# Opening of an eight-core hybrid-encoder kernel: spatial weights cast into place by one queue, bias products inside the first gMLP supertile, first transfers issued ahead of the role branch, new instruction orders

### Which function is being tuned?

```python
mod = silu(c) @ w_ada + b_ada                       # shift, scale, gate
h = rms_norm(x, g_pre) * (1 + scale) + shift
z, xbc, dt_raw, u, v, gt = split(h @ w_in)          # D_IN_PROJ = 5648 columns
xbc, conv_new = causal_conv(xbc, conv_prev, conv_w, conv_b)
y, ssm_new = ssd_scan(...)                          # Mamba-2, 16 heads x 64, state 128
ssd_out = (y + d_skip * xs) * silu(z)
v_n = layer_norm(v, g_v, beta_v)
# w_s: 8 groups of 128x128, lower triangular; b_s its bias
gmlp_out = silu(gt) * u * (w_s @ v_n + b_s)
out = x + gate * rms_norm(concat(ssd_out, gmlp_out) @ w_out, g_post)
```

### Which lines change?

The head's eight "ws" steps no longer stand ahead of the projections: a new order OPEN holds them between the steps of supertile 0 and of the start of supertile 1; the tail's order START likewise holds steps of its first gMLP supertiles. `add` takes a step only once, so later orders skip what OPEN or START has placed. The spatial weights and gvB go straight into their bf16 tiles through GpSimd's queue, and VectorE masks in place. The order of that queue becomes wv, the second pair of rows, wg half 0, gvB, wu half 0, the spatial weights, wg half 1, wu half 1, wx in the head. The second pair of rows has tiles of its own. The first transfers are issued by SyncE before the branch into roles. All orders but the tail's second part are permuted, those of the sample supertile (SAM0, SAM1), LAST, FIN0 and FIN1 among them. In the tail only its first supertile still uses the bank psO for the x projection, not the first two.

```diff
+ORDERS["head"]["OPEN"] = """
+v.0.0 v.0.1 u.0.0 rv.M.1 vs.0.0 sq.M.1 vn.0.0 g.0.0 ge.0.0 vs.0.1 g.0.1 u.0.1 ge.0.1 tr.M.1.0 ue.0.0 ws.0.0 ev.M.1.0
+xs.M.1 ge.0.2 tr.M.1.1 g.0.2 ev.M.1.1 g.0.3 ws.1.0 vn.0.1 ws.0.1 ue.0.1 ws.0.2 ws.0.3 u.0.2 ue.0.2 ws.1.1 ge.0.3
+ws.1.2 g.1.0 vs.1.0 ue.0.3 vn.1.0 me.0.0 v.1.0 u.0.3 mx.0.0 ge.1.0
+""".split()
...
 ORDERS["head"]["SAM0"] = """
-tp.0 xb.0 lx xa.0 sl.0 tb bt o.0 tx o.1 em.0 mc xb.1 xa.1 tp.1 hc cb o.2 sg.0 ew.0 mz shd o.3 sg.1 ew.1 zs ms.0 hu.0
-tp.2 xb.2 ms.1 hu.1 xa.2 ms.2 hu.2 em.1 z.0 ms.3 hu.3 oe ye.0 ym.0 ze.0 gg m2 z.1 ze.1 ye.1 ym.1 sl.1 sl.2 gl
+tp.0 xb.0 em.0 xa.0 bt o.0 tx sl.0 o.1 lx tb hc tp.1 xb.1 mc o.2 cb zs sg.0 o.3 xa.1 mz hu.0 shd xb.2 sg.1 ew.0 ms.0
+gg ms.1 xa.2 ew.1 ze.0 tp.2 hu.1 sl.1 m2 z.0 ze.1 ms.2 ms.3 hu.2 sl.2 hu.3 gl z.1 ye.0 ym.0 ym.1 em.1 oe ye.1
...
-    plan = []
+    plan, placed = [], set()
...
-        if ok:
+        if ok and step not in placed:
+            placed.add(step)
             plan.append(step)
...
-        for k in range(2):
-            for w in range(4):
-                add(k or sm, "ws", k, w)
+        for token in orders["OPEN"]:
+            kind, rest = entry(token)
+            add(True, kind, *rest)
...
-        wsst2 = [wsst, gate5[:].rearrange("p (g m) -> p g m", g=8)]
+        x_of_2 = [b_[1][:].rearrange("p k m -> p (k m)").bitcast(F32) for b_ in (hM, bufC)]
...
-                load_x(*loads[0])
-                e.dma_start(out=cmF[:], in_=cmask_d.rearrange("c p m -> p c m")).then_inc(d_cm, 16)
-                for blk in range(2, 8):
-                    if blk >= 4:
-                        e.wait_ge(ada_mm, blk - 3)
+                for blk in range(4, 8):
+                    e.wait_ge(ada_mm, blk - 3)
                     e.dma_start(out=ada[blk % 4][:].rearrange("p k m -> p (k m)"), in_=w_ada[blk]).then_inc(d_ada[blk % 4], 16)
-
-                    if blk == 7:
-                        load_x(*loads[1])
-                        e.wait_ge(mod_ready, 1)
-                        e.dma_start(out=rowsA[0:NV, :], in_=bada_g).then_inc(d_rows, 16)
-                        e.dma_start(out=rowsB[0:NV, :, :], in_=gpost5.rearrange("j (g m) -> j g m", m=128)).then_inc(d_rows, 16)
-                        e.dma_start(out=rowsB[33:34, :, :], in_=bs_d[sm]).then_inc(d_rows, 16)
-                        e.dma_start(out=rowsA[32:34, :], in_=brow_d).then_inc(d_rows, 16)
-                        if sm:
-                            e.dma_start(out=wsst2[0][:], in_=wsT_d[1]).then_inc(d_ws, 16)
-                        e.dma_start(out=wsst2[1], in_=wsT_d[0]).then_inc(d_ws, 16)
-                        if not sm:
-                            e.dma_start(out=wsst[:].rearrange("p g m -> p (g m)"), in_=gvB_d).then_inc(d_gv, 16)
+                e.dma_start(out=rowsA[0:NV, :], in_=bada_g).then_inc(d_rows, 16)
+                e.dma_start(out=rowsB[0:NV, :, :], in_=gpost5.rearrange("j (g m) -> j g m", m=128)).then_inc(d_rows, 16)
+                e.dma_start(out=rowsB[33:34, :, :], in_=bs_d[sm]).then_inc(d_rows, 16)
+                e.dma_start(out=rowsA[32:34, :], in_=brow_d).then_inc(d_rows, 16)
+                load_x(*loads[2])
...
-                    elif step == ("ws", 0, 1):
-                        e.wait_ge(ws_masked, 1)
-                        e.dma_start(out=wsst[:].rearrange("p g m -> p (g m)"), in_=gvB_d).then_inc(d_gv, 16)
...
-                def load_x_proj():
-                    load_block(wx, 0, B_X, d_wx[0])
-                    if nf:
-                        e.wait_ge(ada_mm, 6)
-                    load_block(wx, 1, B_X + 1, d_wx[1])
-                    load_block(wx, 2, B_X + 2, d_wx[2])
-
                 def load_weights():
 
                     e.wait_ge(ada_mm, 4)
                     if nf:
-                        load_x_proj()
-                    for w_, blk, d_ in ((wg, B_G, d_wg), (wv, B_V, d_wv), (wu, B_U, d_wu)):
-                        for hf in range(2):
-                            load_block(w_, hf, blk + hf, d_[hf])
+                        load_block(wx, 0, B_X, d_wx[0])
+                        load_x_ahead()
+                        load_block(wx, 1, B_X + 1, d_wx[1])
+                        load_block(wx, 2, B_X + 2, d_wx[2])
+                        load_ws()
+                        load_block(wv, 0, B_V, d_wv[0])
+                        load_block(wv, 1, B_V + 1, d_wv[1])
+                        load_gv()
+                        load_block(wg, 0, B_G, d_wg[0])
+                        load_block(wu, 0, B_U, d_wu[0])
+                    else:
+                        load_block(wv, 0, B_V, d_wv[0])
+                        load_block(wv, 1, B_V + 1, d_wv[1])
+                        load_x_ahead()
+                        load_block(wg, 0, B_G, d_wg[0])
+                        load_gv()
+                        load_block(wu, 0, B_U, d_wu[0])
+                        load_ws()
+                    load_block(wg, 1, B_G + 1, d_wg[1])
+                    load_block(wu, 1, B_U + 1, d_wu[1])
                     if not nf:
-                        load_x_proj()
+                        for hf in range(3):
+                            load_block(wx, hf, B_X + hf, d_wx[hf])
+
+                def load_x_ahead():
+                    S, s = pairs[1]
+                    for j in range(2):
+                        row = s * 256 + j * 128
+                        e.dma_start(out=x_of_2[j], in_=xq[row:row + 128, :]).then_inc(d_x2, 16)
+
+                def load_ws():
+                    if sm:
+                        e.dma_start(out=WsT_s, in_=wsT_d[1]).then_inc(d_ws, 16)
+                    e.dma_start(out=WsT[:], in_=wsT_d[0]).then_inc(d_ws, 16)
+
+                def load_gv():
+                    e.dma_start(out=gvB[:], in_=gvB_d).then_inc(d_gv, 16)
...
-                        e.tensor_tensor(out=(WsT[:] if step[1] else WsT_s), in0=wsst2[step[1]][:], in1=cmF[:, 1 + 2 * v, :][:, None, :].to_broadcast([128, 8, 128]),
+                        e.tensor_tensor(out=(WsT[:] if step[1] else WsT_s), in0=(WsT[:] if step[1] else WsT_s), in1=cmF[:, 1 + 2 * v, :][:, None, :].to_broadcast([128, 8, 128]),
                                         op=ALU.mult).then_inc(ws_masked, 1)
-                    elif kind == "ws" and step == ("ws", 1, 3):
-                        e.wait_ge(d_gv, 16)
-                        e.tensor_copy(out=gvB[:], in_=wsst[:].rearrange("p g m -> p (g m)")).then_inc(gv_ready, 1)
...
+        def first_loads(e):
+
+            e.dma_start(out=scT[:], in_=cT).then_inc(d_cT, 16)
+            e.dma_start(out=ada[0][:].rearrange("p k m -> p (k m)"), in_=w_ada[0]).then_inc(d_ada[0], 16)
+            e.dma_start(out=smallc[:, 0:124], in_=small_d).then_inc(d_const, 16)
+            e.dma_start(out=ada[1][:].rearrange("p k m -> p (k m)"), in_=w_ada[1]).then_inc(d_ada[1], 16)
+            for j in range(2):
+                e.dma_start(out=xin[j][:], in_=xq[128 * j:128 * j + 128, :]).then_inc(d_x[j], 16)
+            e.dma_start(out=cmF[:], in_=cmask_d.rearrange("c p m -> p c m")).then_inc(d_cm, 16)
+            for blk in (2, 3):
+                e.dma_start(out=ada[blk][:].rearrange("p k m -> p (k m)"), in_=w_ada[blk]).then_inc(d_ada[blk], 16)
+
         def by_core(which):
 
             def program(e):
+                if which == 4:
+                    first_loads(e)
...
```

More of the change, by code:

```diff
@@ L42 @@
-tr.M.0.0 ev.M.0.0 tr.M.0.1 ev.M.0.1
+sq.F.1 tp.0.0 xa.0.0 rv.F.1 xa.0.1 xs.F.1 xb.0.0 xb.0.1 dq.0 dp.0 sl.0.0 dt.0 xb.0.2 xa.0.2 ce.0 tp.0.1 ev.F.1.0 cu.0
+ev.F.1.1 tr.F.1.0 sq.M.0 tp.0.2 sl.0.1 rv.M.0 xa.0.3 tr.F.1.1 xb.0.3 sl.0.2 ev.M.0.0 tp.0.3 xa.0.4 xb.0.4 tr.M.0.0
+sl.0.3 xa.1.0 tr.M.0.1 sl.0.4 tp.0.4 xd.0.0 tf.0.0 xs.M.0 xb.1.0 ev.M.0.1 hd.0 ws.1.0 xd.0.1 tp.1.0 tf.0.1 ws.1.1 bt.0
+tb.0 ws.1.2 ms.0 hc.1 rv.F.2 sq.F.2 sl.1.0 v.0.0 vs.0.0 vn.0.0 hu.0 xb.1.1 dt.1 dq.1 xa.1.1 v.0.1 tp.1.1 xb.1.2 dp.1
@@ L43 @@
+ce.1 xa.1.2 xs.F.2 cu.1 g.0.0 ge.0.0 ev.F.2.0 sl.1.1 sl.1.2 vs.0.1 tr.F.2.0 vn.0.1 tp.1.2 u.0.0 ue.0.0 ev.F.2.1
+tr.F.2.1 xb.1.3 xa.1.3 tp.1.3 g.0.1 ge.0.1 tp.1.4 sl.1.3 xb.1.4 xa.1.4 sl.1.4 ue.0.1 u.0.1
 """.split()
 ORDERS["tail"]["BESIDE"] = """
-ev.F.0.0 me.-1.0 g.0.0 ge.0.0 sl.-1.4 mx.-1.1 ev.F.0.1 hc.0 tf.-1.0 xb.0.0 me.-1.1 tf.-1.1 xd.-1.0 tb.-1 xa.0.0 tp.0.0
-sl.0.0 v.0.0 xb.0.1 bt.-1 ms.-1 hd.-1 dt.0 xd.-1.1 vs.0.0 xa.0.1 sq.F.1 tp.0.1 dq.0 sl.0.1 u.0.0 xb.0.2 vn.0.0 ue.0.0
-rv.F.1 xa.0.2 tp.0.2 g.0.1 u.0.1 ge.0.1 ue.0.1 xb.0.3 dp.0 xa.0.3 tp.0.3 xs.F.1 v.0.1 cu.0 ce.0 g.0.2 vs.0.1 sl.0.2
@@ L49 @@
[L49 to L58, removed]
@@ L59 @@
-vn.2.0 tr.M.3.0 v.2.1 xd.2.1 dq.3 xa.3.1 tp.3.1 bt.2 ev.M.3.0 vs.2.1 sl.3.0 sl.3.1 xb.3.2 xa.3.2 tr.M.3.1 sq.F.4
-tp.3.2 ev.M.3.1 hd.2 g.2.2 ms.2 rv.F.4 ge.2.2 xb.3.3 dp.3 vn.2.1 xs.F.4 u.2.2 ue.2.2 cu.3 hu.2 xa.3.3 tp.3.3 g.2.3
-ce.3 u.2.3 ge.2.3 ue.2.3 sl.3.2 xb.3.4 mx.2.0 xa.3.4 sl.3.3 tp.3.4 tr.F.4.0 tr.F.4.1
+me.-1.0 ev.F.0.0 g.0.0 sl.-1.4 mx.-1.1 ev.F.0.1 ge.0.0 tf.-1.0 xa.0.0 xb.0.0 hc.0 xd.-1.0 tf.-1.1 sl.0.0 tb.-1 hd.-1
```

(54 more changed lines are left out.)

55 lines of the change are left out of this document (20 added, 35 removed).

### What does the profiler show before the change?

One profiled execution on the slowest core, in us unless ns is written; L12 is line 12 of the kernel. 1 busy time (PEld: TensorE's weight loads), 2 busy tenths in 40 slices (PEclk: granted clock), 3 DMA queues, 4 the chain that ended last, 5 costly groups with the idle time before them and its releaser, 6 DMA issues.

```text
span 1451.4 us, 31349 instructions; the slowest of 8 cores (1398.3 to 1451.4 us)
## 1 busy us (share of the span) xinstructions
...
## 2 busy tenths in 40 slices
...
DMA packets 58645, 149.15 MB, mean 103 GB/s; under 512 B 4721, under 2 KB 27276, under 8 KB 55732
## 3 DMA queue, kind: packets, MB, share of 16 engines
...
## 4 chain that ended last, share of the span: by engine, by line
PE 90%; DMA 4%; DVE 2%; ACT 1%; issue 1%; POOL 1%; SPq 0%; DVEq 0%; ACTq 0%; POOLq 0%
PE psG L1036 20%; PE psO L1282 18%; PE psX L1078 14%; PE psO L1103 9%; PE psX L1036 8%; PE psG L1247 2%; PE psQ L1257 2%; PE psQ L1266 2%; DMA gate<-wsT 2%; DMA ada<-w_ada 1%; PE psQ L1187 1%; PE psQ L1212 1%; PE psQ L1207 1%; PE psQ L1259 1%; PE psG L1155 1%
## 5 line engine op out<-in xcount | busy, mean ns | idle before, releaser
L1627 DVE SCALAR_TENSOR_TENSOR acc<-psX,smallc,acc 128x256 f32<-128x256 f32 x684 | 286.0, 478 | 111.6 <-ACT acc L1391 111.3
L968 POOL TENSOR_TENSOR EW<-EW,mCBT 128x1024 bf16<-128x1024 bf16 x76 | 160.6, 2126 | 140.6 <-ACT EW L1524 140.6
L1078 PE MATMUL psX<-hT,wx 128*128 128x259 bf16 (+1 forms) x1824 | 224.9, 276 | 5.9 <-DVE acc L1627 5.9
L1078 PEld LDWEIGHTS psX<-hT,wx 128*128 128x128 bf16 x1824 | 175.2, 98 | 44.8 <-issue 7.3
L1391 ACT ACTIVATE acc<-psX,smallc 128x256 f32<-128x256 f32 x228 | 124.9, 562 | 99.6 <-PE psX L1078 99.4
L957 POOL TENSOR_TENSOR M<-DA,cmF 128x1024 bf16<-128x1024 f32 x76 | 142.7, 1902 | 16.3 <-DMA gc_scr<-bufC 15.5
L1036 PE MATMUL psG<-hT,wz 128*128 128x256 bf16 x1216 | 150.5, 282 | 0.0
L1282 PE MATMUL psO<-wout,bufB 128*128 128x512 bf16 x608 | 143.5, 379 | 0.0
L1282 PE MATMUL psO<-wout,gC 128*128 128x512 bf16 x608 | 140.4, 379 | 2.9 <-DVE tmpo L1841 2.9
L1103 PE MATMUL psO<-wv,hM 128*128 128x512 bf16 x608 | 138.0, 380 | 0.0
L1036 PEld LDWEIGHTS psG<-hT,wz 128*128 128x128 bf16 x1216 | 120.8, 101 | 23.1 <-issue 4.3
...
## 6 DMA issues: line engine op xcount, KB each, us to landing
...
ada<-w_ada SPq DMA_DIRECT2D x8, 1024.0 KB, 9.9
```

The lines of the kernel that those rows point to most:

```text
L968: e.tensor_tensor(out=EW[:, hh * 8:(hh + 1) * 8, :], in0=EW[:, hh * 8:(hh + 1) * 8, :], in1=mCBT[:, hh:hh + 1, :].to_broadcast([128, 8, 12 ...
L1078: r = e.matmul(dst, lhsT=wx[:, t // 2, kc, (2 * (t % 2) + c) * 128:(2 * (t % 2) + c + 1) * 128], rhs=hT[g % 2][:, kc, 4:260] if g == nf + ...
L1627: op = e.scalar_tensor_tensor(out=dst, in0=src, scalar=cw[:, i, k:k + 1], in1=dst, op0=ALU.mult, op1=ALU.add)
```

### What were the times without the change?

| what | value |
|---|---|
| time, 3 runs | 1450.27 us (1449.97 to 1451.05) |
| the profiled execution | 1453.04 us, span of its slowest core (core 2) 1451.4 us |
| span of the heads (cores 0, 2, 4, 6) | 1449.1, 1451.4, 1449.9, 1449.1 us |
| span of the tails (cores 1, 3, 5, 7) | 1398.3, 1400.8, 1404.2, 1398.5 us |
| mean granted TensorE clock | 0.958 (core 2) to 0.966 (core 3) |
| busy on core 2 | TensorE 93%, VectorE 56%, ScalarE 54%, GpSimd 50% |
| core 2, 50 to 75 us | TensorE busy 3.27 us, clock 0.50, DMA share 1.02 |
| core 2, 75 to 100 us | TensorE busy 6.27 us, clock 0.50, DMA share 0.94 |
| core 2, 100 to 125 us | TensorE busy 25.00 us, clock 0.84, DMA share 0.63 |
| core 2, 200 to 500 us | TensorE busy 300.00 us, clock 1.00 |
| core 2, 600 to 620, 620 to 640, 640 to 660 us | TensorE busy 14.06, 15.17, 18.01 us |
| core 2, 760 to 780, 780 to 800, 800 to 820 us | TensorE busy 14.44, 18.31, 14.24 us |
| core 3 (tail), 50 to 150 us | TensorE busy 57.63 us (18.79 + 15.93 + 10.63 + 12.28) |

### Did it help?

The edit saved 1.7% of the run time.

The changed kernel took 1425.86 us (median of 4 runs, lowest 1424.81) beside 1450.12 us for the kernel before; the ratio is 0.9829, with a 95% interval of 0.981 to 0.9849. That is a gain of about 24 us where 38 us were forecast, and the median lies 0.9 us outside the range of 1402 to 1425 us, at its very edge. In the profiled execution the heads' spans fell from 1449.1 to 1451.4 us to 1420.4 to 1423.4 us, those of the tails from 1398.3 to 1404.2 us to 1364.8 to 1368.2 us, so the heads still set the time.

A forecast was written before the change was run, and what follows sets the result against it. The prediction took the heads to set the time and the weight queue to bound their opening: 1450.3 us less 34 us for the opening and 4 us for new orders elsewhere gives 1412 us, range 1402 to 1425 us.

The forecast's parts named there:

- the heads set the time and the tails stay below: Whole kernel: head spans some 45 to 50 us longer than the tails', so the head's opening counts in full.
- The first v product: Head's opening: with wv put first in the queue, v can start at about 55 us.
- supertile 0 would be over a few us after the last weight block, a gain of 34 us in the opening: Head's opening: the weight queue bounds it; supertile 0 ends a few us after the last block, gaining 34 us.
- The first mixing: Head's opening: first mixing product expected at about 92 us, where it stood at 126.1 us before.
- the last block at 80 to 86 us: Head's weight queue: wg half 1 and wu half 1, behind 2.5 MB more of transfers, estimated at 80 to 86 us.
- The bias term: Head's opening: bias products fall into a stretch where TensorE waits for the next block anyway; no separate size given.
- it took TensorE to be full from the first mixing product on: Head after the opening: TensorE was full before from the first mixing product on and only slides forward.
- new orders elsewhere give back 3 to 6 us: TensorE's idle gaps, 13 us each in 600 to 660 us and the sample supertile, may give back 3 to 6 us.

### Why the direction was right and the size was wrong

**What made the kernel faster.** About two thirds of the gain come from the permuted orders of the even cores (the heads, which set the time) outside the opening, one third from the opening. With those orders put back and everything else changed, the kernel took 1443.14 us instead of 1425.86: the orders are worth 17.3 us, the rest 8.0 us. Putting back the two orders of the sample supertile alone gave 1433.46 us, so they are worth 6 to 8 us. There TensorE's waits for VectorE's states fell from 11.2 to 3.9 us. The remaining 9 to 10 us of the orders are, by the distance between the traces, made where part 1 passes into part 2; TensorE's waits for the convolution's accumulators went from 5.9 to 0.8 us there. No run put back the orders of this place alone, but two runs together separate it. From the last normalised v tile to the first output tile the four heads took 73.1 to 74.7 us before and 66.1 to 69.0 us in the changed kernel; with all the later orders put back they took 71.7 to 73.4 us, with those of the sample supertile alone put back 65.9 to 66.2 us.

**Right: the heads set the time and the tails stay below.** The tails' spans were 1364.8 to 1368.2 us, the heads' 1420.4 to 1423.4 us. The first v product came at 57.3 us, forecast at about 55 us. Gains in the opening did reach the end: core 2 of the changed kernel was 9.7 and 8.4 us ahead at its 9th and 10th normalised v tile (223 and 236 us) and still so at the 33rd and 34th (517 and 531 us).

**Wrong: supertile 0 would be over a few us after the last weight block, a gain of 34 us in the opening.** It gained about 8 us (9 in the trace). The first mixing came at 117.2 us, not at 92 us. The trace of the changed kernel shows the same work on TensorE (478 products) from 53.5 to 146.3 us as from 52.0 to 153.7 us before: 72.1 us busy where it was 61.8 us, and 20.7 us idle where it was 39.9 us. Behind the last weight block's landing the first mixing product did not follow after a few us but after 25: 13.5 us of projections (8.0 us of them for supertile 1 already), 7.3 us of bias products and 4.3 us of waits. The step missed two things that were each shown by a run.

- *The weights came later than forecast.* The prediction put the last block at 80 to 86 us, which fits a queue of GpSimd that starts when it did before, at 24.8 us; it started at 33.4 us and the block landed at 92.2 us. The cause is in the change itself: with the first transfers ahead of the branch the odd cores read from the start, and the even core's rate from 5 to 15 us fell from 398 to 411 GB/s to 299 to 306 GB/s. With the transfers back inside the roles the block landed at 84.3 us, the first mixing products of the heads came at 105.6 to 111.7 us and not at 111.7 to 117.2 us, and the kernel took 1418.99 us, 7 to 10 us less. TensorE of core 2 felt the late weights at the first half of wu (a wait of 3.4 us, not of 1.7), not at the last block, which it reached 5 us after its landing. So this part of the change takes time from the cores that set the time of the kernel and gives it to cores that have 50 us to spare. The Trainium skill, page "HBM Reference", section "Specifications (TRN2)", says that the two cores of a pair share the memory's bandwidth, and that one alone measures about 425 GB/s and each of two about 358. The trace agrees in kind (398 to 411 alone); with both at work it shows less, 299 to 314 GB/s from 5 to 15 us and 328 and 338 GB/s from 15 to 20 us.
- *The bias term was not free.* The prediction put its products into a stretch where TensorE waits anyway. Where they stood there was no such stretch: from 79.8 us on TensorE of core 2 waited for no weight block, and the bias products, whose spatial weights had landed by 78.8 us, stood in its order from 92.6 to 107.7 us, with their ScalarE copies (1.3 us of wait) and a second bias row whose transfer is issued only at 98.9 us (2.9 us of wait). With most of the term left out, the kernel took 1414.91 us, 11 to 12 us less.

Two other explanations were tried. Taking g ahead of u, so that TensorE need not stand idle 3.4 us for wu, left the time at 1425.45 us: on core 2 it then waited 4.1 us for the second half of wg.

The other is the clock. The granted clock of the opening was 0.79, and at its lower level (1.2 and not 2.4 GHz) a projection of 1.9 us took 3.6 us; TensorE was busy 10.3 us longer with the same 478 products than before. Adding products that nobody reads raised the granted clock to 0.90, and the time was 1427.73 us, so no gain showed. But 28 of the 94 extra products stood behind the wait for wu and took 3.2 us of their own, so this does not show that the clock costs nothing. With most of the bias term left out, the three projections behind it took 8.3 us and not 11.6 us, and with the transfers back inside the roles the first u product of core 2 took 1.9 us and not 3.6 us, so a part of both gains told above is the clock's. How large its part is stays open.

The two shown parts make 18 to 22 us of the missing 26 us (34 - 8), if they add; they were not run together. Of the rest, 4.5 us may be the wait for the dt values that ends at 122.9 us: the projections that fill this place in the order ALONE (that of the supertiles behind the opening) had already been placed by OPEN and were skipped. It stands in the trace of the changed kernel and in those of the runs with the extra products and without most of the bias term, and no run took it away. The prediction had nothing for it, as it took TensorE to be full from the first mixing product on.

**Wrong: new orders elsewhere give back 3 to 6 us.** They gave 17. The prediction had the idle time of both places (13 us each in 600 to 660 us and in the sample supertile) and took at most a quarter of it as to be won; the gain is two thirds of it. Where part 1 passes into part 2, about half of the gain was not idle time: TensorE's busy time fell from 61.7 to 57.6 us at a granted clock of 0.87 and not 0.82, a term that the prediction did not have. The two errors, 26 us too much and 13 us too little, partly cancelled in the sum; that the time came out at the edge of the range is luck.
